# A PSUM bank for each own retention-key tile, and the forget weights scaled and split after the second weight group

**Profiler page.** The page is one execution under the profiler, slowest core; times in us unless marked ns, Lnnn a source line. Parts: engine busy times, 40 slices in busy tenths (PEclk is TensorE's granted clock), DMA queues, the critical chain, the costliest instruction groups (busy, mean ns, idle before and its releaser), DMA issues.

```text
span 513.7 us, 8910 instructions; the slowest of 8 cores (507.6 to 513.7 us)
## 1 busy us (share of the span) xinstructions
PE 489.7 (95%) x3795; PEld 432.9 (84%) x3795; DVE 249.1 (48%) x452; ACT 150.3 (29%) x255; POOL 21.8 (4%) x28
## 2 busy tenths in 40 slices
PE   3999879999999999999999989998999999999997
PEld 3988778879887797879988968876699999999997
DVE  2968754427433486913464374376124147634300
ACT  3733140004122287123333241254013113431100
POOL 0000000000000000004000330120000000000000
PEclk9999979999999999999999999899999999999999
DMA  8947005002200462206925699969684898865881
GB/s 204 322 132 201 1 0 186 1 0 56 109 1 1 128 203 72 93 22 189 301 104 206 226 299 302 350 217 311 215 307 163 279 299 282 296 240 198 301 308 59
DMA packets 19598, 92.28 MB, mean 180 GB/s; under 512 B 4024, under 2 KB 5696, under 8 KB 11112
## 3 DMA queue, kind: packets, MB, share of 16 engines
q1 hardware_dynamic: 17208, 74.81, 43.6%
q0 software_dynamic: 2352, 16.91, 10.5%
HBM read 90.07 MB, written 1.64 MB: 179 GB/s over the span
## 4 chain that ended last, share of the span: by engine, by line
PE 87%; DVE 4%; ACT 4%; DMA 3%; issue 1%; SPq 0%; DVEq 0%; ACTq 0%
PE psum L216 34%; PE psum L421 8%; PE psum L423 8%; PE psum L422 8%; PE psum L1113 3%; PE psum L513 2%; PE psum L514 2%; PE psum L515 2%; PE psum L444 2%; DMA x_again<-x_before 2%; PE psum L263 1%; PE psum L1078 1%; PE psum L1067 1%; PE psum L1054 1%; DMA weights<-group 1%; PE psum L1297 1%
## 5 line engine op out<-in xcount | busy, mean ns | idle before, releaser
L216 PE MATMUL psum<-h,weights 128*128 128x132 f32 x768 | 87.7, 276 | 0.7 <-DVE normed L1892 0.7
L216 PEld LDWEIGHTS psum<-h,weights 128*128 128x128 f32 x768 | 86.9, 190 | 0.8 <-DVE normed L1892 0.8
L216 PE MATMUL psum<-h_own,weights 128*128 128x132 f32 x576 | 72.3, 285 | 5.4 <-ACT rk_t L631 4.1
L216 PEld LDWEIGHTS psum<-h_own,weights 128*128 128x128 f32 x576 | 69.1, 197 | 8.2 <-ACT rk_t L631 4.2
L421 PE MATMUL psum<-w_high,h_high 128*128 128x512 f32 x168 | 67.5, 402 | 0.0
L423 PE MATMUL psum<-w_high,h_low 128*128 128x512 f32 x168 | 66.0, 393 | 0.0
L422 PE MATMUL psum<-w_low,h_high 128*128 128x512 f32 x112 | 44.4, 397 | 0.0
L423 PEld LDWEIGHTS psum<-w_high,h_low 128*128 128x128 f32 x168 | 31.7, 189 | 7.4
L421 PEld LDWEIGHTS psum<-w_high,h_high 128*128 128x128 f32 x168 | 31.5, 188 | 6.9
L1892 DVE TENSOR_TENSOR normed<-psum,rs 128x132 f32<-128x132 f32 x48 | 14.1, 295 | 44.1 <-PE psum L216 42.4
L216 PE MATMUL psum<-m,weights 128*128 128x132 f32 x256 | 29.0, 276 | 0.0
(11 more groups left out here) (340 smaller groups left out, 713.1 us busy)
## 6 DMA issues: line engine op xcount, KB each, us to landing
weights<-group SPq DMA_DIRECT2D x50, 1024.0 KB, 6.8
weights<-group SPq DMA_DIRECT2D x5, 768.0 KB, 14.7
x_again<-x_before SPq DMA_DIRECT2D x7, 512.0 KB, 11.8
scratch<-x_before_t SPq DMA_DIRECT2D x6, 512.0 KB, 8.4
weights_apart<-group SPq DMA_DIRECT2D x3, 768.0 KB, 8.3
weights<-group SPq DMA_DIRECT2D x4, 512.0 KB, 9.4
k_dec<-x_own_t SPq DMA_DIRECT2D x2, 264.0 KB, 6.3
x_own<-x_own_t SPq DMA_DIRECT2D x1, 528.0 KB
```

The costliest lines, as they stand in the source:

```text
L216: mm = pe.matmul(out[:, 0:NO], w[:, k, P * i:P * i + P], rhs[:, k, :], start=(k == 0), stop=(k == rows - 1))
```

**Starting point.**

| | before |
|---|---|
| median of three executions | 517.37 us (514.47 to 517.73) |
| profiled execution, its own time | 515.67 us |
| its span on the slowest core (core 3) | 513.7 us |
| spans of the eight cores | 507.6 to 513.7 us |
| TensorE matmul busy | 489.7 us, 95% of the span |
| VectorE busy | 249.1 us, 48% |
| ScalarE busy | 150.3 us, 29% |
| mean granted TensorE clock, core 3 | 0.990 |
| DMA, mean over the span | 180 GB/s |

**Reference program.**

```python
h = rms_norm(x, g_norm)                       # x * rsqrt(mean(x*x) + eps) * g
p = jnp.einsum('bld,dc->blc', h, w_in)
fq, fk, fv, ff, fg, rq, rk, rv, rg = _split(p, EVEN_COLS)
...
logf = jax.nn.log_sigmoid((ff + b_f).astype(F32))        # forget gates: 8 columns
rk = rope(rk.reshape(B, L, H_RET, RET_DK), pos) * (RET_DK ** -0.5)
...
kdec = kf * jnp.exp(lg[None, :] * (L - 1.0 - i)[:, None])[None, :, :, None]
S_new = jnp.exp(lg * L)[None, :, None, None] * S_prev + jnp.einsum('blhd,blhe->bhde', kdec, vf)
```

**Modification.** The four own retention-key tiles are written to banks 3, 4, 5 and 6 and leave banks 0 and 1 to the sums of squares. ScalarE's copy of the forget weights, and VectorE's scaling and subtraction of them, come after the split of the second weight group instead of before it.

```diff
--- before.py
+++ after.py
@@ -202,12 +202,16 @@
             single_at[0] += 1
             return banks.one(use)
 
-        def own_tile(pe, g, name, i, rhs, among=2, ready=None):
+        def own_tile(pe, g, name, i, rhs, among=2, ready=None, bank=None):
 
 
             _, _, rows, cols = GROUPS[g]
             w, use = weights(g), (name, (g, i))
-            out = single(pe, use, among)
+            if bank is None:
+                out = single(pe, use, among)
+            else:
+                banks.open(pe, use, bank)
+                out = banks.one(use)
             for k in range(rows):
                 if i == 0 and k % (rows // len(SLOTS_OF[g])) == 0:
                     wait_weights(pe, g, k // (rows // len(SLOTS_OF[g])))
@@ -457,10 +461,10 @@
                 else:
                     sum_squares(j - 1)
             pe.wait_ge(own_ready, 1)
-            e.own_tile(pe, G_RK, "rk_own", 0, h_own)
+            e.own_tile(pe, G_RK, "rk_own", 0, h_own, bank=3)
             sum_squares(NP - 1)
             for i in range(1, HP):
-                e.own_tile(pe, G_RK, "rk_own", i, h_own)
+                e.own_tile(pe, G_RK, "rk_own", i, h_own, bank=3 + i)
             for j in range(NP):
                 project_chunk(j, 1, "rk")
 
@@ -672,11 +676,10 @@
                     act.activation(own_sd, banks.one("own_ss", NO), ACT.Sqrt, scale=1.0 / D, bias=e.eps[:]).then_inc(
                         banks.free("own_ss"), 1)
                 root(j)
+            banks.wait_written(act, ("v", NP - 1))
+            split_and_take(1, "rk_own", e.rk_t)
             act.wait_ge(ff_padded, 2)
             act.activation(w_ff_parts[:, :, 0:H], w_ff_gain[:], ACT.Copy).then_inc(ff_split, 1)
-
-            banks.wait_written(act, ("v", NP - 1))
-            split_and_take(1, "rk_own", e.rk_t)
             banks.wait_written(act, "v_own")
             act.activation(e.v_all[:, NP, :], banks.one("v_own"), ACT.Copy).then_inc(banks.free("v_own"), 1)
             banks.wait_written(act, "v_new")
@@ -838,13 +841,13 @@
                     dve.tensor_tensor(h_own[:], h_own[:], own_rs.unsqueeze(1).broadcast_to([P, KD, NO]), ALU.mult).then_inc(
                         own_ready, 1)
             dve_steps.did(dve.tensor_tensor(rs_squared[:], rs_all[:, :, P], rs_all[:, :, P], ALU.mult))
+            split(1)
             dve.wait_ge(ff_landed, 16)
             dve.tensor_tensor(w_ff_gain[:], w_ff[:], g_own[:].unsqueeze(2).broadcast_to([P, KD, H]), ALU.mult).then_inc(
                 ff_padded, 1)
             dve.wait_ge(ff_split, 1)
             dve.tensor_tensor(w_ff_parts[:, :, 32:32 + H], w_ff_gain[:], w_ff_parts[:, :, 0:H].bitcast(F32),
                               ALU.subtract).then_inc(ff_split, 1)
-            split(1)
 
             dve.wait_ge(tables_landed, 16 * 8)
             for j in range(NP):
```

**Predicted.** TensorE was taken to bound the kernel; 4.13 us of idle time and 2.81 us of slow tiles, 6.9 us together, off 517.37 gave 510.4 us, range 507.0 to 514.0.

**After the run.** Change in run time: -1.2%.

| | before | after |
|---|---|---|
| median of four executions each | 515.92 us (513.52 to 517.73) | 508.55 us (507.92 to 508.84) |
| ratio after / before | | 0.988, 95% interval 0.985 to 0.991 |
| profiled execution, its own time | 515.67 us | 508.84 us |
| its span on the slowest core | 513.7 us (core 3) | 506.9 us (core 2) |
| TensorE matmul busy | 489.7 us, 95% | 487.6 us, 96% |

The change made the kernel 1.2% faster. By the medians it is 7.4 us, by the ratio 6.2 us (interval 4.9 to 7.6).

What follows compares the result with a forecast made beforehand.

Steps and rivals of the forecast that it cites:

- The main cause: Second own retention-key tile waits for ScalarE's copy of the first, sharing its bank; a bank each saves 4.13 us idle.
- The second cost of the stop: Three own tiles behind the stop take 8.45 us, clock partly 0.50; at full clock 5.64, saving 2.81 us.
- The sum: 4.13 us of idle time plus 2.81 us of slow tiles, 6.9 us together; 517.37 - 6.9 = 510.4 us.
- The caution that some cores would gain less: On some cores the clock may be low for a shorter time, taking about a microsecond off the gain.
- the later weight loads would move along: Later weight loads and gathers are released by TensorE and VectorE and move with them.
- The next wait: Second weight group's split, read by first retention-key chunk: slices at 65.6 + 0.7 k, TensorE at 68.3 + 0.7 k; nothing lost.
- The strongest way to lose: Clock falls later, inside retention-key chunks; some 14 us of full-rate matmuls at half speed, 524 us; slower by over 1%: 0.03.

**Why the prediction was right, and where it was loose.**

The prediction was 510.4 us, in a range of 507.0 to 514.0; the kernel took 508.55 us.

**The main cause.** Before the change TensorE stood still for 4.13 us on every core, because the second own retention-key tile needed the PSUM bank of the first, and ScalarE copied that tile out, at 66.50 on core 3, only behind the forget weights and two slices of the weight split:

```profile
64.86 0.22 DVE L842 TENSOR_TENSOR w_ff_gain<-w_ff,g_own 128x64 f32<-128x64 f32 x1
65.11 0.26 ACT L676 ACTIVATE w_ff_parts<-w_ff_gain 128x64 fp32r<-128x64 f32 x1 [2.02 <-DVE w_ff_gain L842]
65.27 1.32 ACT L639 ACTIVATE w_high<-weights,g_own 128x512 fp32r<-128x512 f32 x2
```

A bank for each tile removes the stop. The banks alone, with the forget weights left where they were, took 539.61 us on a chip on which the full change took 539.67 and the kernel before 547.03. The Trainium skill, "Perfetto Trace Analysis", section "Matmuls", says that independent matmul groups should rotate through different PSUM banks, so that the evacuation of one overlaps the next group's matmuls. This trace agrees: with the two banks shared, the wait was 4.13 us; with one each it is gone.

**The second cost of the stop.** The prediction added 2.81 us because the three tiles behind the stop ran in 8.45 us, with the granted clock at 0.50 (1.2 GHz) for a stretch of them, against 5.64 us at full clock (2.4 GHz). This held: after the change they take 5.65 us. With the stop filled by 17 throw-away matmuls and everything else as before, the clock stayed at 1.00, the tiles took 5.67 us, and the kernel took 544.10 us against 547.03 on its chip, 2.9 us less (1.8 us less on the four cores with the higher clock). So the clock fell behind the stop, and doesn't fall at that place when TensorE is kept busy. The Trainium skill, "TensorE: Matmul & The Clock Gate", section "HAM oscillation — how this bites in real kernels", describes a TensorE that waits for data and then starts its next matmuls at half clock. The trace agrees: 4.13 us of waiting, here for a bank, then 0.50.

**The sum.** 4.13 + 2.81 = 6.9 us was forecast; core 3 gained 12.61 - 5.54 = 7.07 us between the last sum of squares and the first retention-key chunk, and the whole kernel 7.4 us by its medians, 6.2 by the ratio. The caution that some cores would gain less also shows in the traces: on three of eight cores the tiles had taken 7.3 us before, and the stretch became 5.95 us shorter there. The forecast also said that the later weight loads would move along, and the next one did, by 7.06 us on core 3.

**The next wait.** The forecast was that the split of the second weight group would stay ahead of TensorE. It did: its first low part was ready 2.5 us before TensorE loaded it on core 3, and no wait for it shows in the stretch.

**Where it was loose.** It priced the change as a whole and did not say that the reordering of the forget weights is worth nothing once the banks are apart. It worked out the split's start only for the new order (63.1). The same sum for the old order, from a split that starts at 65.3, would have shown that TensorE still finds every slice ready, and so that half of the change is idle: with the banks alone the first low part was ready 1.3 us before it was loaded. The reordering is worth something only with the shared bank: alone it cut the stop to 1.85 us and the time by 2.2 us, with a ratio of 0.996 (0.994 to 0.998). The two gains therefore don't add. The 2.81 us for slow tiles was read on core 3 alone; over the eight cores it was 1.7 to 2.9 us. The absolute time was 1.85 us too high, and 1.45 us of that is the baseline, whose median moved from 517.37 to 515.92 us when one more execution was added.

**The strongest way to lose**, a clock that falls later, inside the retention-key chunks, and costs 14 us, didn't come about: the granted clock is 1.00 on all eight cores over the whole stretch from 60 to 110 us. No row shows where the 14 us of that rival come from.

**What to carry to other kernels.**

When the engine that sets the time waits for a buffer whose reader is only queued behind other work, look first for a free buffer, and only then for a better order in the reader's queue: here the first took away 4.13 us, and the second only 2.28 of them. Price a stop of TensorE by its length and by the slow matmuls behind it, read from rows at both clock levels; here the second part was 1.7 to 2.9 us, depending on the core, on top of 4.13. When a change has two halves, work out the new critical wait for each half alone before adding them.

**What the runs showed of the hardware.**

A stop of 1.85 us was enough to lower the clock. With the forget weights moved and the banks still shared, the granted clock fell from 0.81 to 0.50 only when TensorE was already working again, 0.2 to 1.7 us after the stop's end depending on the core. It was back at 0.81 3.6 to 5.1 us after the stop's end, and the three tiles took 8.10 us, against 6.77 us without a stop on the same chip (the kernel with only the banks changed, cores 0, 1, 6 and 7). I had thought that the shorter stop might be harmless.

The same stop doesn't cost the same on every core. In the kernel before, the stop of 4.13 us was followed by tiles of 7.34 us on core 0, where the clock stood at 0.50 for about 3.4 us, and of 8.45 us on core 3, where it stood there for about 6.7 us. Why it stayed low for longer on some cores is open.

The granted clock also stood at 0.81 for long stretches on another chip. There the kernel before took 556.27 us instead of 515.92, 8% more, for the same work; the mean granted clock was 0.88 to 0.89 on most of its cores, against 0.99 or more in the trace on the first chip. The windows of core 1 and of core 3 in one execution of the kernel with only the banks changed, on that chip (stretch, length, busy by engine, clock, DMA share, GB/s):

```profile
60.00:80.00 20.00, 20.00 (x112) 18.26 (x111) 12.92 (x18) 6.55 (x15) 0.00 (x0) 0.81 0.12 39
```

```profile
60.00:80.00 20.00, 20.00 (x121) 17.49 (x120) 13.75 (x27) 6.18 (x14) 0.00 (x0) 1.00 0.33 119
```

A matmul of 512 columns was recorded with 0.43 us at 0.81 and 0.39 us at 1.00. The Trainium skill, "TensorE: Matmul & The Clock Gate", section "Seeing it yourself", tells of a peak-current limit that holds a whole die at 13/16 of the clock, 81.2%. The value agrees with the 0.81. That it takes whole dies doesn't agree in this execution, where cores 0 and 1 were held at 0.81 from 20 to 160 us and cores 2 and 3 of the same die ran at 1.00 all that time; the measurement decides. The same change gained 7.4 us by the medians on the chip with 515.92 us before and 7.4 us on one with 547.03 us before. By the four cores with the higher clock it was 5.4 us on the latter, so the close agreement of the two medians should not be leaned on.
